# The 24 gate columns of the odd mixer: a product of their own, or part of a tile of 280 columns

### What is the reference?

```python
NSA_HEADS, NSA_WIDTH, KV_WIDTH, CONF_WIDTH = 8, 512, 128, 512
ODD_PARTS = (NSA_WIDTH, KV_WIDTH, KV_WIDTH, KV_WIDTH, KV_WIDTH, KV_WIDTH, KV_WIDTH,
             3 * NSA_HEADS, 2 * CONF_WIDTH)

u = h @ w_in_odd        # h: 256 x 1024; columns split by ODD_PARTS
# columns 1024:1280 are the last two key/value parts, 1280:1304 the 24 gates
...
gates = sigmoid(u[:, 1280:1304])
```

### What does the change do?

The gate columns lie right behind columns 1024:1280 in the matrix, so one tile of 280 columns (8 x 280 = 2240 floats in a partition) takes both. The last of the three slots of `raw`, `whi` and `wlo` becomes 192 floats longer, and the slots are counted so that this tile falls into the last one. The small load, the copy, the subtraction, their semaphores and their buffers go; the two masks move to the tail of the long slot. TensorE makes 24 products of 280 columns for each half of the tokens in place of 24 of 24 columns and 24 of 256.

```diff
+WIDE = 256 + 24
...
-    mix1 += [token(w, 512, 0), token(w, 512, 1), feature(w, 1024)]
+    mix1 += [token(w, 512, 0), token(w, 512, 1), w.rearrange("(k p) n -> p k n", p=P)[:, :, 1024:1024 + WIDE]]
...
-        raw = sb("raw", [P, RAW, TILE])
-        whi = sb("whi", [P, SPLIT, TILE], F32R)
-        wlo = sb("wlo", [P, SPLIT, TILE], F32R)
+        raw = sb("raw", [P, (RAW - 1) * TILE + KC * WIDE])
+        whi = sb("whi", [P, (SPLIT - 1) * TILE + KC * WIDE], F32R)
+        wlo = sb("wlo", [P, (SPLIT - 1) * TILE + KC * WIDE], F32R)
...
-        unit_r, hide_r = (t[:, :, :].rearrange("p k n -> p (k n)") for t in (gwhi, gwlo))
+        unit_r, hide_r = (t[:, SPLIT * TILE:SPLIT * TILE + P + HD] for t in (whi, wlo))
...
+        N_WIDE = N_MIX1 + 6
...
+        def place(t, n):
+
+            at = (n - N_WIDE - 1) % SPLIT * TILE
+            return t[:, at:at + (KC * WIDE if n == N_WIDE else TILE)]
...
             n = GT
             pe.wait_ge(lo_ready, n + 1)
-            pe.wait_ge(g_lo, 1)
             hi, lo = w_parts(n, KC)
             for i in range(NT):
                 tok = slice(i * P, (i + 1) * P)
                 for k in range(KC):
-                    mm = product(ps[:, 2 + i, 256:280], hhi[:, k, tok], hlo[:, k, tok], gwhi[:, k, :],
-                                 gwlo[:, k, :], k == 0, k == KC - 1)
-                for k in range(KC):
-                    mm = product(ps[:, 2 + i, 0:256], hhi[:, k, tok], hlo[:, k, tok], hi[:, k, :],
+                    mm = product(ps[:, 2 + i, 0:WIDE], hhi[:, k, tok], hlo[:, k, tok], hi[:, k, :],
                                  lo[:, k, :], k == 0, k == KC - 1)
                 if i == 0:
                     turn_twice()
...
-                (gwr[:, :, :], w_gate),
...
-            act.wait_ge(m1_early, 16 * 5)
-            nc.scalar.activation(gwhi[:, :, :], gwr[:, :, :], ACT.Copy).then_inc(g_hi, 1)
...
-            dve.wait_ge(g_hi, 1)
-            nc.vector.tensor_tensor(gwlo[:, :, :], gwr[:, :, :], gwhi[:, :, :].bitcast(F32),
-                                    ALU.subtract).then_inc(g_lo, 1)
...
-            pool.wait_ge(m1_early, 16 * 5)
+            pool.wait_ge(m1_early, 16 * 4)
```

More of the change, by code:

```diff
@@ L123, in tile_list @@
     return mix0, mix1
-SCRATCH = 18600
+SCRATCH = 18440
 PE_TAPS, LATE_TAPS = CONF_K, 3
@@ L156, in build @@
         dwl = sb("dwl", [P, PE_TAPS], F32R)
-        gwhi = sb("gwhi", [P, KC, 24], F32R)
-        gwlo = sb("gwlo", [P, KC, 24], F32R)
         ident = sb("ident", [P, P])
@@ L248, in build @@
         unseen = carve(NT, N_CMP)
-        gwr = carve(KC, 24)
         gth = carve(NT, 24)
@@ L353, in build @@
             sem("pv_done"), sem("o_copied"))
-        m1_early, m1_late, zpad_set, g_hi, g_lo, gate_tanh, gate_ready = (
-            sem("m1_early"), sem("m1_late"), sem("zpad_set"), sem("g_hi"), sem("g_lo"), sem("gate_tanh"),
+        m1_early, m1_late, zpad_set, gate_tanh, gate_ready = (
+            sem("m1_early"), sem("m1_late"), sem("zpad_set"), sem("gate_tanh"),
             sem("gate_ready"))
@@ L402, in split_hi @@
                 act.wait_ge(tile_used, i * 6 + (n0 - SPLIT + 1))
-            nc.scalar.activation(whi[:, n0 % SPLIT, :], raw[:, n0 % RAW, :], ACT.Copy).then_inc(hi_ready, 1)
+            nc.scalar.activation(place(whi, n0), place(raw, n0), ACT.Copy).then_inc(hi_ready, 1)
         def split_hi_half(act, n, h):
@@ L409, in split_hi_half @@
             act.wait_ge(tile_used, n - SPLIT + 1)
-            nc.scalar.activation(whi[:, n % SPLIT, c], raw[:, n % RAW, c], ACT.Copy).then_inc((half_hi, hi_ready)[h], 1)
+            nc.scalar.activation(place(whi, n)[:, c], place(raw, n)[:, c], ACT.Copy).then_inc((half_hi, hi_ready)[h], 1)
         def split_lo_half(dve, n, h, count):
@@ L420, in split_lo_half @@
                 dve.wait_ge(half_hi, count - 1)
-            nc.vector.tensor_tensor(wlo[:, n % SPLIT, c], raw[:, n % RAW, c], whi[:, n % SPLIT, c].bitcast(F32),
+            nc.vector.tensor_tensor(place(wlo, n)[:, c], place(raw, n)[:, c], place(whi, n)[:, c].bitcast(F32),
                                     ALU.subtract).then_inc((half_lo, lo_ready)[h], 1)
@@ L427, in split_lo @@
             dve.wait_ge(hi_ready, i * 6 + (n0 + 1))
-            nc.vector.tensor_tensor(wlo[:, n0 % SPLIT, :], raw[:, n0 % RAW, :],
-                                    whi[:, n0 % SPLIT, :].bitcast(F32), ALU.subtract).then_inc(lo_ready, 1)
+            nc.vector.tensor_tensor(place(wlo, n0), place(raw, n0), place(whi, n0).bitcast(F32), ALU.subtract).then_inc(lo_ready, 1)
         def load_tile(sp, n0, src, i=0):
@@ L433, in load_tile @@
                 sp.wait_ge(lo_ready, i * 6 + (n0 - RAW + 1))
-            sp.dma_start(raw[:, n0 % RAW, :].rearrange("p (k n) -> p k n", k=src.shape[1]),
-                         src).then_inc(tile_landed[n0 % RAW], 16)
+            sp.dma_start(place(raw, n0).rearrange("p (k n) -> p k n", k=src.shape[1]), src).then_inc(tile_landed[n0 % RAW], 16)
         def product(dst, l_hi, l_lo, r_hi, r_lo, first, last):
@@ L443, in w_parts @@
         def w_parts(n, k):
-            s = n % SPLIT
-            return (whi[:, s, :].rearrange("p (k n) -> p k n", k=k), wlo[:, s, :].rearrange("p (k n) -> p k n", k=k))
+            return tuple(place(t, n).rearrange("p (k n) -> p k n", k=k) for t in (whi, wlo))
         def mm_feature(n, bank):
@@ L548, in first @@
         def first(t, f):
-            return t[:, 0, :].rearrange("p (k n) -> p k n", k=KC)[:, :, f * P:(f + 1) * P]
+            return place(t, 0).rearrange("p (k n) -> p k n", k=KC)[:, :, f * P:(f + 1) * P]
         NORM_BANK = (None, (2, 0), (0, 2), (0, 2), (0, 2))
@@ L1238, in m1_loads @@
             k_norm = a["k_norm"][0]
-            w_gate = a["w_in_odd"][0].rearrange("(k p) n -> p k n", p=P)[:, :, 1280:1304]
             early_loads = (
-                (gwr[:, :, :], w_gate),
                 (gains[:, 0, :], a["q_norm"][0].partition_broadcast(P)),
```

### What does the profiler show before the change?

The page is one execution under the profiler, slowest core; times in us unless marked ns, Lnnn a source line. Parts: engine busy times, 40 slices in busy tenths (PEclk is TensorE's granted clock), DMA queues, the critical chain, the costliest instruction groups (busy, mean ns, idle before and its releaser), DMA issues.

```text
span 1001.7 us, 16640 instructions
## 1 busy us (share of the span) xinstructions
PE 988.3 (99%) x6809; PEld 892.2 (89%) x6809; DVE 621.3 (62%) x836; ACT 493.9 (49%) x734; POOL 211.5 (21%) x176
## 2 busy tenths in 40 slices
PE   9999999999999999999999999999999999999998
PEld 8989999999889888799999997878887888999996
DVE  5866554545579889774444456756564746756664
ACT  5346344343445565654343436456555555646451
POOL 0005970000032121000000000313752704910100
PEclk9999999999999999999999999999999999999999
DMA  8764655565567321346565563655354535563361
GB/s 262 224 205 146 217 176 202 171 205 171 178 189 220 127 85 43 126 169 201 178 195 182 190 229 127 210 168 168 127 169 168 171 124 169 168 198 102 125 209 43
DMA packets 120529, 168.69 MB, mean 168 GB/s; under 512 B 6452, under 2 KB 89492, under 8 KB 120468
## 3 DMA queue, kind: packets, MB, share of 16 engines
q1 hardware_dynamic: 119888, 167.53, 51.8%
q10 hardware_dynamic: 580, 0.30, 0.1%
HBM read 165.36 MB, written 2.46 MB: 168 GB/s over the span
## 4 chain that ended last, share of the span: by engine, by line
PE 92%; DVE 5%; ACT 2%; issue 1%; POOL 0%; DVEq 0%; ACTq 0%; POOLq 0%
PE ps L439 26%; PE ps L440 25%; PE ps L441 25%; PE ps L848 3%; PE ps L822 2%; PE ps L836 2%; PE ps L493 1%; DVE scratch_sb L1458 1%; PE ps L662 1%; PE ps L2628 1%; PE ps L2031 1%; PE ps L503 1%; PE ps L496 1%; DVE hlo_sb L630 1%; DVE nmax_sb L917 1%
## 5 line engine op out<-in xcount | busy, mean ns | idle before, releaser
L428 DVE TENSOR_TENSOR wlo_sb<-raw_sb,whi_sb 128x2048 fp32r<-128x2048 f32 x145 | 337.7, 2330 | 209.4 <-ACT whi_sb L403 209.1
L403 ACT ACTIVATE whi_sb<-raw_sb 128x2048 fp32r<-128x2048 f32 x146 | 279.3, 1914 | 184.2 <-PE ps L441 163.3
L439 PE MATMUL ps<-hhi_sb,whi_sb 128*128 128x256 f32 x1008 | 282.8, 281 | 1.7 <-ACT scratch_sb L2158 1.3
L440 PE MATMUL ps<-hlo_sb,whi_sb 128*128 128x256 f32 x1008 | 281.3, 279 | 0.0
L441 PE MATMUL ps<-hhi_sb,wlo_sb 128*128 128x256 f32 x1008 | 281.3, 279 | 0.0
L439 PEld LDWEIGHTS ps<-hhi_sb,whi_sb 128*128 128x128 f32 x1008 | 189.5, 188 | 3.9 <-issue 2.7
L440 PEld LDWEIGHTS ps<-hlo_sb,whi_sb 128*128 128x128 f32 x1008 | 189.4, 188 | 0.9
L441 PEld LDWEIGHTS ps<-hhi_sb,wlo_sb 128*128 128x128 f32 x1008 | 189.4, 188 | 0.0
L439 PE MATMUL ps<-whi_sb,hhi_sb 128*128 128x512 f32 (+1 forms) x304 | 119.4, 393 | 0.0
L440 PE MATMUL ps<-wlo_sb,hhi_sb 128*128 128x512 f32 (+1 forms) x304 | 116.5, 383 | 0.0
L441 PE MATMUL ps<-whi_sb,hlo_sb 128*128 128x512 f32 (+1 forms) x304 | 116.5, 383 | 0.0
(11 more groups left out here) (333 smaller groups left out, 1403.8 us busy)
## 6 DMA issues: line engine op xcount, KB each, us to landing
raw_sb<-w_in SPq DMA_DIRECT2D x45, 1024.0 KB, 5.2
raw_sb<-ffn_gate SPq DMA_DIRECT2D x22, 1024.0 KB, 5.4
raw_sb<-ffn_up SPq DMA_DIRECT2D x22, 1024.0 KB, 5.4
raw_sb<-ffn_down SPq DMA_DIRECT2D x22, 1024.0 KB, 5.0
raw_sb<-w_in_odd SPq DMA_DIRECT2D x9, 1024.0 KB, 5.2
raw_sb<-w_in_even SPq DMA_DIRECT2D x8, 1024.0 KB, 8.9
raw_sb<-w_branch SPq DMA_DIRECT2D x6, 1024.0 KB, 5.2
scratch_sb<-bias_rows_dram SPq DMA_DIRECT2D x40, 128.0 KB, 2.9
```

The costliest lines, as they stand in the source:

```text
L403: nc.scalar.activation(whi[:, n0 % SPLIT, :], raw[:, n0 % RAW, :], ACT.Copy).then_inc(hi_ready, 1)
L428: nc.vector.tensor_tensor(wlo[:, n0 % SPLIT, :], raw[:, n0 % RAW, :], whi[:, n0 % SPLIT, :].bitcast(F32), ALU.subtract).then_inc(lo_ready, 1)
L439: nc.tensor.matmul(dst, l_hi, r_hi, start=first, stop=False)
L440: nc.tensor.matmul(dst, l_hi, r_lo, start=False, stop=False)
```

### How fast was the old version?

| what | before |
| --- | --- |
| median of three runs | 1003.98 us (1003.47 to 1005.04) |
| span of the profiled execution | 1001.7 us |
| TensorE (PE) busy | 988.3 us, 99% |
| VectorE (DVE) busy | 621.3 us, 62% |
| ScalarE (ACT) busy | 493.9 us, 49% |
| GpSimd (POOL) busy | 211.5 us, 21% |
| chain that ended last | PE 92%, DVE 5%, ACT 2%, issue 1% |
| PE / DVE busy in 310 to 320 us | 10.00 / 9.96 of 10 us |
| PE / DVE busy in 320 to 330 us | 10.00 / 9.74 of 10 us |
| PE / DVE busy in 330 to 340 us | 10.00 / 7.49 of 10 us |
| PE / DVE busy in 380 to 390 us | 8.46 / 9.86 of 10 us, granted clock 0.83 |

### Faster or slower?

New time over old: 0.9977, so close to no change.

The change made the kernel faster by 0.23%: the ratio of the times with it to those of the kernel before is 0.9977, with a 95% interval of 0.9969 to 0.9986. The medians of 15 executions each are 1002.44 and 1004.25 us. In a second comparison the same kernel gave 0.9981 (0.9972 to 0.9991).

The account below looks back on a forecast made before the run. TensorE was taken as the limit over the program, with VectorE as full between 310 and 334 us. Of some 5.1 us saved on TensorE, 0.9 us was to pass to the end: 1003.0 us, range 1001.4 to 1004.2.

Parts of the forecast that it names:

- What TensorE saves: In the product, 24 matmuls of 280 columns take about 3.07 us instead of 5.60 per 128 tokens; some 5.1 us saved.
- The first key turn: It cannot start before about 315.2 us, behind GpSimd's copy that waits for VectorE; the first 2.5 us nearly all lost.
- VectorE's longer subtraction: Subtraction of the tile ahead of GpSimd's copy grows from 2.3 to about 2.5 us.
- The second key turn: Moves from 330.29 towards 327.7 us, but scaled keys on VectorE end at 328.2, so 2.1 us are left.
- The scores: TensorE is ready at 332.9 us, but VectorE's query remainder holds them until 334.0 instead of 334.94; 0.9 us gained.
- what the clock does to the sum: TensorE idles near 313 and 333 us, the clock falls, twice 2 us lost: about 1006 us; chance of slower 0.05.
- The wait near 333 us: TensorE idles some 1 us there ahead of the scores, waiting for VectorE's query remainder.
- The class called likeliest: Whole kernel's time stays within 0.2% of the kernel before; chance 0.8.
- the one with 0.15: Whole kernel gets faster by over 0.2%; chance 0.15, with up to 4 us let through if VectorE's list starts earlier.

### Why was the prediction right, and where it was not?

**What TensorE saves.** The forecast was that 24 matmuls of 280 columns take 3.07 us for half of the tokens, where 48 matmuls took 5.60. In the changed kernel 18 of them took 2.31 us (309.36 to 311.67), a step of 0.128, so 24 take 3.08. That was right: in the kernel before, the 24-column matmuls cost nearly as much as those of 256 columns, 0.112 against 0.118 us a step. The Trainium skill, page "TensorE: Matmul & The Clock Gate", section "LDWEIGHTS (loading the stationary operand)", gives the load of a stationary operand of P columns as about P/1.2 ns, which for 128 columns is an estimate of 107 ns. The step of 0.112 us agrees with it; no run here varies the load, so that the load sets the step is not shown.

**The first key turn.** It was to stay where it was, since GpSimd's copy ahead of it waits for VectorE. It did: 6.40 us after the turn of the queries against 6.39, and TensorE waited 2.28 us for that copy. VectorE's longer subtraction took 2.48 us (2.5 in the forecast).

**The second key turn.** It was to come 2.1 us earlier, held by the scaled keys (counted from its start in the chain, 330.29; the timeline has 330.12). In the profile it came 0.80 us earlier (20.39 us after the queries against 21.19) and nothing held it: after the new wait the clock fell (0.83 from 310 to 320 us), and the second half of the product ran at the lower level for most of its time. The work between the two key turns took 13.99 us, against 12.40 in a run with less work on VectorE, where the clock did not fall, so the fall cost TensorE 1.6 us. The forecast had put this at nothing in its sum. With the first turn moved behind both halves, the second came 2.0 us earlier and did wait for the scaled keys, for 2.7 us.

**The scores.** They were to come 0.9 us earlier, with TensorE there first and VectorE's query remainder holding them. They came 0.81 us earlier: 25.13 us after the queries in place of 25.94, in two profiles of either kernel. But the reason was another in these executions. TensorE was not there first; it was busy without a gap, needed 4.74 us from the second key turn to the scores as before (4.75), and reached them 0.2 us after the remainder had ended. The fall of the clock had used up the lead over VectorE that it was to have. That the size still came out is luck: the time lost to the clock left TensorE within 0.2 us of VectorE's limit. That VectorE would hold the scores where the clock does not fall is argued from the end of its remainder, 24.92 us after the queries; no trace of the changed kernel shows it. The times fit it: with two later waits of TensorE filled with idle products, the five executions of the changed kernel without a fall (mean clock 1.000) were no faster than the six with one (0.998), 1002.16 against 1001.81 us.

**The cause, and the number that shows it.** TensorE's product is 5.1 us shorter, 2.5 us in each half of the tokens, and 0.8 us of that reach the scores. The first half's 2.5 us turn into a wait ahead of the first key turn, which VectorE's unchanged list sets through GpSimd's copy; of the second half's, the clock that fell after this wait took 1.6. With 13 convolution taps on VectorE cut to 8 columns, the kernel before stayed at 1004.4 us and the changed one fell to 998.4 us: the wait shrank to 0.69 us, the clock did not fall behind it, and the scores came 4.07 us earlier in place of 0.81. With the tile loaded as one but multiplied as two products again, the time was back at 1004.7 us, so the loads and splits that went had no share. And with the first key turn moved behind both halves the time stayed at 1002.3 us.

**The step that failed: what the clock does to the sum.** The forecast took the clock as a risk for the changed kernel alone, with falls after two waits, one near 313 and one near 333 us, that would lose 2 us each and make it about 1006 us; otherwise it made the time from 0.9 us only. The measured distance is 1.7 us between the medians of all executions (1004.11 and 1002.42), twice that. The wait near 333 us did not come. The clock did fall after the one near 313 us, in all three profiles of the changed kernel that have this wait, and it cost TensorE 1.6 us but the scores at most 0.2, by the end of VectorE's remainder. In the kernel before, TensorE is the limit of this stretch; in the variant with two products, where it is too, the stretch with a fall in it was 1.5 us longer (27.44 against 25.94). And executions with a low clock are rarer and cheaper in the changed kernel: 8 of 26 have a mean granted clock under 0.998 and average 1003.7 us; of the kernel before it is 29 of 60 with 1005.5 us. Where the clock was 0.998 or more, the averages are 1002.26 and 1003.41 us, 1.15 us apart, nearer to the 0.81 of the traces. So about half of the distance is the gain at the scores, and the rest goes with the falls of the clock.

**What stays open.** Which falls make up that rest is not settled. With the two longest waits after 375 us filled with idle products, on another chip, the changed kernel had no execution under 0.998, but the kernel before kept 4 of 12, about 3 us longer than its others, and no profile shows where; the two filled kernels were still 1.6 us apart. That these are falls between 310 and 330 us, which the changed kernel would absorb, fits two things and is argued, not shown: the one trace with a fall there while TensorE was the limit, and the filled changed kernel, whose executions with one fall (0.998) were no longer than those without (1001.81 and 1002.16 us). Open too is why the first norm's transposes started sooner in all six profiles with the tile of 280 columns (8.57 to 9.30 us) than in all four without it (9.56 to 10.09).

The time of 1003.0 us was 0.6 us above the measured one and the range held it. The class called likeliest, within 0.2% (0.8), did not come out on the point estimate, and the one with 0.15, faster by over 0.2%, did: it is 0.23%, with an interval from 0.14 to 0.31% that reaches into the likeliest class.

### What carries over to other kernels?

Columns beside a tile that is multiplied by the same stationary operand are nearly free: 24 columns cost 0.010 us a matmul when joined to 256 (0.118 to 0.128), and 0.112 us by themselves. But before counting what one engine saves, follow the list of the other engine that runs full beside it up to the next meeting point; here 0.8 of 5.1 us got through, and 3.3 us off VectorE's list let another 3.3 us through (4.07 in place of 0.81), half of it because the clock did not fall after the shorter wait. When a size comes out as forecast, look at which engine the last step really waited for: here it was not the one in the forecast. And when changes of a fifth of a per cent are compared, take many executions and their clocks, and measure stretches within a trace from an event just ahead of the change.

### What was not expected of the hardware?

The same program differs from one execution to the next in its time and its granted clock: the kernel before ran from 1002.3 to 1007.4 us, with a mean clock between 0.999 and 0.993. The start differs too. The warm-up products went four or five to half a microsecond until about 7.5 us in one execution of the kernel before and until about 6.5 us in another, and seven from there on, and the first norm's transposes behind them started at 10.09 and 9.56 us. That this is the clock rising is argued from the rate; the row of the clock says 1.00 all along. The Trainium skill, page "TensorE: Matmul & The Clock Gate", section "What's actually happening", says of the point at which the clock rises that "it depends on where in the window your first matmul lands", as the window does not start anew with the kernel. These two starts fit that.

The clock can also fall where TensorE had just been busy without a gap: with two products again it was busy for 8.00 of 8.00 us up to 312 us, and the granted clock of the next 4 us was 0.59. What a fall costs depends on what TensorE would have done with the time. In the changed kernel a fall cost TensorE 1.6 us between the two key turns and the scores still came after 25.1 us, sooner than the 25.9 of the kernel before without one, as VectorE's limit was 0.2 us away. With the first key turn moved behind both halves, a fall ahead of the scores brought them 1.6 us later than that (26.73).

GpSimd's copies changed with VectorE's work beside them: two copies of 256 columns took 4.40 us in the kernel before and 2.33 with VectorE's taps cut to 8 columns, and 4.60 and 2.53 in the changed one.
